# Dilated attention on eight cores: queries, probabilities and sums in the order of parity, residue modulo 16 and number

## What was changed

The queries in `QZ`, and with them the probabilities and the sums in `XY`, were in the order of positions (the sums split by parity). They are now ordered by parity, then by residue modulo 16, then by number (position divided by 16). The mask table is permuted on the host to match. The score matmuls of units 0 to 3 and 12 to 19 read queries without a step; those of units 4 to 11 read and write runs of 8 or 16 columns. The value matmuls read probabilities without a step. `QZ` copies from a step of 16 elements; `FM`, the closing product, reads with a step of 64 and writes with one of 2. The order of events, the number of instructions and their columns stay.

```diff
@@ -569,36 +569,58 @@
             kind, c, t0, nt = GTILES[g]
             return GPIECES.index((kind, c // 2 * 2)), 128 * (c % 2)
 
+        def by_residue(a):
+
+            return a.rearrange("p (i r z) -> p z r i", r=8, z=2)
+
+        def keys(hp, k0, step):
+            return KT[:, hp, sl(k0, 128, step)]
+
+        def queries(hp, r, i0, n):
+
+            v = QZ[hp % 2].rearrange("p e (r i) -> p e r i", r=16)
+            return v[:, :, r, i0:i0 + n]
+
+        def places(e, r, i0, n):
+            return XY[:, e].rearrange("p (r i) -> p r i", r=16)[:, r, i0:i0 + n]
+
+        def rq(r):
+
+            return 8 * (r % 2) + r // 2
+
         def unit_scores(u):
+
+            hp, i = u // 20, u % 20
+            every = slice(0, 16)
+            if i < 4:
+                return [(keys(hp, 4 * i + s, 16), queries(hp, slice(rq(4 * i + s), rq(4 * i + s) + 1), 0, 64), 128 * s, 64) for s in range(4)]
+            if i == 4:
+                return [(keys(hp, 1920, 1), queries(hp, every, 0, 8), 0, 128), (keys(hp, 2944, 1), queries(hp, every, 56, 8), 256, 128)]
+            if i < 12:
+                m = i - 5
+                return [(keys(hp, 2048 + 128 * m, 1), queries(hp, every, 8 * m, 16), 0, 256)]
+            r = i % 4
+            four = sl(rq(r), 4, 2)
+            if i < 16:
+                return [(keys(hp, 2048 + r, 4), queries(hp, four, 0, 64), 0, 256)]
+            return [(keys(hp, 2560 + r, 4), queries(hp, four, 32, 32), 0, 128), (keys(hp, 1536 + r, 4), queries(hp, four, 0, 32), 256, 128)]
+
+        def unit_values(u, e):
 
             i = u % 20
             if i < 4:
-                return [(sl(4 * i + s, 128, 16), sl(4 * i + s, 64, 16), 128 * s, 64) for s in range(4)]
+                return [(4 * i + s, slice(128 * s + 64 * e, 128 * s + 64 * e + 64), places(e, slice(rq(4 * i + s), rq(4 * i + s) + 1), 0, 64)) for s in range(4)]
+            half = [slice(0, 8), slice(8, 16)]
             if i == 4:
-                return [(slice(1920, 2048), slice(0, 128), 0, 128), (slice(2944, 3072), slice(896, 1024), 256, 128)]
+                return [(v, slice(c + 128 * e + 64 * par, c + 128 * e + 64 * par + 64), places(e, half[par], i0, 8)) for (v, c, i0) in ((16, 0, 0), (24, 256, 56)) for par in range(2)]
             if i < 12:
                 m = i - 5
-                return [(slice(2048 + 128 * m, 2176 + 128 * m), slice(128 * m, 128 * m + 256), 0, 256)]
+                return [(17 + m, slice(256 * e + 128 * par, 256 * e + 128 * par + 128), places(e, half[par], 8 * m, 16)) for par in range(2)]
             r = i % 4
+            four = sl(rq(r), 4, 2)
             if i < 16:
-                return [(sl(2048 + r, 128, 4), sl(r, 256, 4), 0, 256)]
-            return [(sl(2560 + r, 128, 4), sl(512 + r, 128, 4), 0, 128), (sl(1536 + r, 128, 4), sl(r, 128, 4), 256, 128)]
-
-        def unit_values(u, e):
-
-            i = u % 20
-            if i < 4:
-                return [(4 * i + s, slice(128 * s + 64 * e, 128 * s + 64 * e + 64), sl((s % 2) * 512 + (4 * i + s) // 2, 64, 8)) for s in range(4)]
-            if i == 4:
-                return [(v, sl(c + 128 * e + par, 64, 2), slice(512 * par + o, 512 * par + o + 64)) for (v, c, o) in ((16, 0, 0), (24, 256, 448)) for par in range(2)]
-            if i < 12:
-                m = i - 5
-                return [(17 + m, sl(256 * e + par, 128, 2), slice(512 * par + 64 * m, 512 * par + 64 * m + 128)) for par in range(2)]
-            r = i % 4
-            c = (r % 2) * 512 + r // 2
-            if i < 16:
-                return [(29 + r, slice(256 * e, 256 * e + 256), sl(c, 256, 2))]
-            return [(33 + r, slice(128 * e, 128 * e + 128), sl(c + 256, 128, 2)), (25 + r, slice(256 + 128 * e, 384 + 128 * e), sl(c, 128, 2))]
+                return [(29 + r, slice(256 * e, 256 * e + 256), places(e, four, 0, 64))]
+            return [(33 + r, slice(128 * e, 128 * e + 128), places(e, four, 32, 32)), (25 + r, slice(256 + 128 * e, 384 + 128 * e), places(e, four, 0, 32))]
 
         def unit_mask(u):
             i = u % 20
@@ -677,8 +699,8 @@
                     n = SLOT_OF['QK', u]
                     if n >= 2:
                         E.wait_ge(s_exp, n - 1)
-                    for kt, qs, c, nq in unit_scores(u):
-                        ins = E.matmul(out=ps_unit(u)[:, c:c + 2 * nq].rearrange("p (e q) -> p e q", e=2), lhsT=KT[:, hp, kt], rhs=QZ[hp % 2][:, :, qs], start=True, stop=True)
+                    for ks, qs, c, nq in unit_scores(u):
+                        ins = E.matmul(out=ps_unit(u)[:, c:c + 2 * nq].rearrange("p (e r i) -> p e r i", e=2, i=qs.shape[3]), lhsT=ks, rhs=qs, start=True, stop=True)
                     ins.then_inc(s_qk, 1)
                 elif ev[0] == 'PV':
                     u = ev[1]
@@ -694,8 +716,8 @@
                         E.wait_ge(s_vin[2], 48 * (hp + 1))
                     E.wait_ge(s_pt, u + 1)
                     for e in range(2):
-                        for n, (vt, pc, oc) in enumerate(unit_values(u, e)):
-                            ins = E.matmul(out=XY[:, e, oc], lhsT=Vt[:, vt, 64 * e:64 * e + 128], rhs=PTf[u % 3][:, pc], start=(u % 20 == 0 and n < 2), stop=False, skip_group_check=True)
+                        for n, (vt, pc, to) in enumerate(unit_values(u, e)):
+                            ins = E.matmul(out=to, lhsT=Vt[:, vt, 64 * e:64 * e + 128], rhs=PTf[u % 3][:, pc].rearrange("p (r i) -> p r i", i=to.shape[2]), start=(u % 20 == 0 and n < 2), stop=False, skip_group_check=True)
                     ins.then_inc(s_pv, 1)
                 elif ev[0] == 'G':
                     g, j0, j1 = ev[1], ev[2], ev[3]
@@ -1027,7 +1049,7 @@
             E.memset(QZ[0][64:128, 0], 0.0).then_inc(s_qz, 1)
             E.memset(QZ[0][0:64, 1], 0.0).then_inc(s_qz, 1)
             for h in range(2):
-                E.tensor_copy(out=QZ[0][64 * h:64 * h + 64, h], in_=QTA[64 * h:64 * h + 64, 0, 0:1024]).then_inc(s_qzc, 1)
+                E.tensor_copy(out=QZ[0][64 * h:64 * h + 64, h].rearrange("p (z r i) -> p z r i", z=2, r=8), in_=by_residue(QTA[64 * h:64 * h + 64, 0, 0:1024])).then_inc(s_qzc, 1)
             E.memset(KTsP.rearrange("p h t -> p (h t)"), 0.0).then_inc(s_qs, 1)
             E.wait_ge(s_qs, 2)
             for b in range(4):
@@ -1045,7 +1067,7 @@
                     else:
                         E.wait_ge(s_qk, SLOT_OF['QK', 20 * hp - 21] + 1)
                     for e in range(2):
-                        E.tensor_copy(out=QZ[hp % 2][64 * e:64 * e + 64, e], in_=QTA[64 * e:64 * e + 64, hp, 0:1024]).then_inc(s_qzc, 1)
+                        E.tensor_copy(out=QZ[hp % 2][64 * e:64 * e + 64, e].rearrange("p (z r i) -> p z r i", z=2, r=8), in_=by_residue(QTA[64 * e:64 * e + 64, hp, 0:1024])).then_inc(s_qzc, 1)
                 elif ev[0] == 'XC':
                     hp = ev[1]
                     E.wait_ge(s_pv, 20 * (hp + 1))
@@ -1062,7 +1084,8 @@
                     E.wait_ge(s_rd, hp + 1)
                     for par in range(2):
                         cs = slice(512 * par, 512 * par + 512)
-                        E.tensor_tensor(out=QTA[npp, hp, sl(par, 512, 2)], in0=XYc[e][npp, cs], in1=rD[npp, cs], op=ALU.mult).then_inc(s_fm, 1)
+                        E.tensor_tensor(out=QTA[npp, hp, sl(par, 512, 2)].rearrange("p (i r) -> p i r", r=8), in0=XYc[e][npp, cs].rearrange("p (r i) -> p i r", r=8),
+                                        in1=rD[npp, cs].rearrange("p (r i) -> p i r", r=8), op=ALU.mult).then_inc(s_fm, 1)
                 elif ev[0] == 'GY':
                     g = ev[1]
                     nt = GTILES[g][3]
@@ -1368,7 +1391,15 @@
     near = prev * float(valid[1920])
     far = prev[:, 0:64] * valid[16 * i][:, None]
     own = cur + cur * same
-    mt = np.concatenate([far] * 8 + [near, near, cur, cur] + [cur, prev] * 2 + [own, prev + same] * 2 + [own, own, near, near], axis=1)
+    def order(n):
+
+        return np.arange(n).reshape(n // 16, 8, 2).transpose(2, 1, 0).reshape(-1)
+
+    def order4(n):
+        return np.arange(n).reshape(n // 4, 4).T.reshape(-1)
+    o1, o2, o4, o8 = order(128), order(256), order4(128), order4(256)
+    mt = np.concatenate([far] * 8 + [near[:, o1]] * 2 + [cur[:, o1]] * 2 + [np.concatenate([cur, prev], axis=1)[:, o2]] * 2 +
+                        [np.concatenate([own, prev + same], axis=1)[:, o8]] * 2 + [own[:, o4]] * 2 + [near[:, o4]] * 2, axis=1)
     return tab.reshape(128, -1), np.ascontiguousarray(mt.astype(np.float32))
 
 ```

## The program it belongs to

```python
DILATIONS = ((128, 1), (512, 4), (2048, 16))

def _dilated_attention_prompt(q, k, v):
    ...
    for window, d in DILATIONS:
        qb, kb, vb = to_res(q), to_res(k), to_res(v)
        ...
        s = jnp.einsum('brnqhk,brnshk->brnhqs', qb, kcat) * scale
        ...
        p, lse = _softmax_lse(s, mask)
        o = jnp.einsum('brnhqs,brnshk->brnqhk', p, vcat)
        ...
    return _combine(outs, lses)
```

## Baseline

| | |
|---|---|
| time, median of 3 runs | 1114.93 us (1112.08 to 1218.64) |
| the profiled execution | 1117.22 us, its span 1115.7 us on the slowest core |
| spans of the 8 cores | 1105.2 to 1115.7 us |
| mean granted clock of TensorE | 0.969 to 0.977 of full speed |
| TensorE matmul busy | 998.0 us, 89% of the span |
| VectorE, ScalarE, GpSimd busy | 529.4, 452.9, 221.1 us |
| score matmuls (L681) | 296, 101.7 us busy |
| value matmuls (L698) | 736, 83.9 us busy |
| gate projection (L711) | 768, 145.0 us busy |
| the stretch from 619 to 1000 us, in the attention stage | TensorE busy 346.7 of 381 us, VectorE 201.8, ScalarE 209.4; DMA engines 75% busy |

### Its profile

How to read it: one execution, slowest core, us unless ns; L and a number is a source line. 1 busy time by engine, 2 the same in 40 slices (tenths; PEclk the granted TensorE clock), 3 DMA queues, 4 the chain that set the end, 5 groups by cost and what they waited for, 6 DMA issues and landing times.

```text
span 1115.7 us, 19397 instructions; the slowest of 8 cores (1105.2 to 1115.7 us)
## 1 busy us (share of the span) xinstructions
PE 998.0 (89%) x6320; PEld 540.6 (48%) x6320; DVE 529.4 (47%) x909; ACT 452.9 (41%) x791; POOL 221.1 (20%) x240
## 2 busy tenths in 40 slices
PE   1569998999999899988799979999899989899996
PEld 1334444455544343434465435666666656544442
DVE  2556312555566470168514765455545554523333
ACT  2444222444445222344312225666666666711111
POOL 1123201221143570022202530111112111100000
PEclk9989999999999899989899999999999999999998
DMA  9998012243354259800791943598979995534431
GB/s 216 201 205 168 31 57 84 89 147 109 110 153 141 80 86 207 174 3 1 115 180 19 130 70 70 101 165 159 167 138 165 178 171 116 109 120 166 155 127 52
DMA packets 105760, 137.68 MB, mean 123 GB/s; under 512 B 42416, under 2 KB 88752, under 8 KB 100240
## 3 DMA queue, kind: packets, MB, share of 16 engines
q0 software_dynamic: 45136, 55.62, 33.4%
q1 hardware_dynamic: 51248, 67.12, 20.8%
q10 hardware_dynamic: 9280, 13.70, 3.6%
HBM read 165.44 MB, written 26.54 MB: 172 GB/s over the span
## 4 chain that ended last, share of the span: by engine, by line
PE 66%; DMA 11%; DVE 7%; ACT 7%; issue 6%; ACTq 1%; POOL 0%; DVEq 0%; SPq 0%; POOLq 0%
PE ps L635 31%; PE ps L767 11%; PE ps L711 6%; DMA arena<-w_in 5%; PE ps L681 5%; PE ps L633 5%; PE ps L698 4%; DMA arena<-vscr 2%; DMA vscr<-arena 2%; PE ps L619 1%; ACT arena L867 1%; PE ps L645 1%; DVE arena L972 1%; DMA arena<-b_s 1%; DVE arena L988 1%
## 5 line engine op out<-in xcount | busy, mean ns | idle before, releaser
L635 PE MATMUL ps<-arena 128*128 128x512 bf16 (+1 forms) x2176 | 496.9, 386 | 31.0 <-DMA arena<-w_in 10.3
L635 PEld LDWEIGHTS ps<-arena 128*128 128x128 bf16 (+1 forms) x2176 | 210.1, 99 | 282.1 <-issue 53.4
L1165 POOL TENSOR_TENSOR arena<-arena 128x512 f32<-128x512 f32 (+1 forms) x68 | 101.3, 1489 | 310.9 <-ACT arena L809 309.2
L711 PE MATMUL ps<-arena 128*128 128x344 bf16 (+1 forms) x768 | 145.0, 317 | 1.6 <-DVE arena L1104 1.0
L867 ACT ACTIVATE arena<-ps 128x512 bf16<-128x512 f32 x160 | 93.9, 593 | 98.1 <-PE ps L681 95.7
L767 PE MATMUL ps<-arena 128*128 128x512 bf16 (+1 forms) x576 | 125.9, 382 | 5.0 <-DVE arena L1108 5.0
L958 DVE TENSOR_TENSOR arena<-arena 128x256 f32<-128x256 f32 (+1 forms) x68 | 67.9, 999 | 121.0 <-ACT arena L809 119.6
L1058 DVE TENSOR_TENSOR arena<-arena 128x512 bf16<-128x512 bf16 x160 | 67.4, 423 | 114.1 <-ACT arena L867 113.3
L681 PE MATMUL ps<-arena 128*128 128x128 bf16 (+2 forms) x296 | 101.7, 426 | 7.1 <-DVE arena L1030 3.7
L711 PEld LDWEIGHTS ps<-arena 128*128 128x128 bf16 x768 | 75.7, 102 | 52.5 <-issue 13.3
L796 ACT ACTIVATE arena<-ps 128x512 bf16<-128x512 bf16 (+1 forms) x68 | 39.0, 574 | 151.9 <-PE ps L645 148.6
(11 more groups left out here) (107 smaller groups left out, 857.7 us busy)
## 6 DMA issues: line engine op xcount, KB each, us to landing
arena<-w_in POOLq DMA_DIRECT2D x10, 2048.0 KB, 24.4
arena<-x_halo SPq DMA_DIRECT2D x16, 1024.0 KB, 8.7
arena<-x_own SPq DMA_DIRECT2D x16, 1024.0 KB, 6.5
vscr<-arena ACTq DMA_DIRECT2D x48, 192.0 KB, 2.2
arena<-w_in POOLq DMA_DIRECT2D x8, 1024.0 KB, 16.9
arena<-ckt POOLq DMA_DIRECT2D x16, 512.0 KB, 7.8
arena<-cvt POOLq DMA_DIRECT2D x16, 512.0 KB, 8.0
y_own<-arena SPq DMA_DIRECT2D x8, 1024.0 KB, 4.4
```

The lines of the kernel that those rows point to most:

```text
L635: ins = E.matmul(out=nbank(k)[0:nt, :], lhsT=xnT[:, j, t0:t0 + nt], rhs=W[:, j, :], start=(j == 0), stop=(j == 15))
L711: ins = E.matmul(out=gbank(g), lhsT=WG[w % 3][:, j, cs:cs + 128], rhs=xnT[:, j, t0:t0 + nt], start=(j == 0), stop=(j == 15))
L1165: E.tensor_tensor(out=rt_.rearrange("p (h f) -> p h f", h=8)[0:nt], in0=raw_.rearrange("p (h f) -> p h f", h=8)[0:nt], in1=C, op=ALU.mult) ...
```

## Timing with the edit

About level: a run takes 0.22% more time than it did.

The changed kernel took 1117.58 us (median of 20 runs) against 1115.27 us of the kernel before (20 runs): 1.0022 times the time before, 95% interval 1.0012 to 1.0031. Nothing was gained. Some executions of any kernel here are several per cent slower on one half of the cores, and every ratio leaves them out.

The account below looks back on a forecast made before the run. The prediction took TensorE, almost without a gap in the attention stage, to bound the kernel. 1115 - 54 (matmuls) + 14 (ScalarE) + 3 (copy) gave about 1078 us; it predicted 1077 us, range 1060 to 1099 us.

Parts of the forecast that it names:

- the closing product should change little: Attention stage, VectorE's product at the end of a head pair: expected to change little, with no term in the sum.
- 2 to 3 us for the copy: Query copy of 0.414 us loses its plain order, takes about 1.1 us, may hold up a mask or two.
- The matmuls' own saving: Attention stage: score and value matmuls without a step save 6.2 to 7.1 us a head pair, 50 to 57 us.
- The other way that I had named: Short runs read like step 16 (45 us), written like step 2 (13 us): about 1136 us; no chance of its own.
- a matmul that gets shorter moves the end: Attention stage, some 380 us: TensorE runs almost without a gap, so shorter matmuls shorten the kernel.
- 14 us for ScalarE: Between head pairs, about 1.8 us of gain per pair turns into longer TensorE waits for ScalarE, 14 us in all.
- as I had feared: Score matmuls: strided keys still loaded as weights, 128 columns each, so 0.5 to 0.72 us counted per unit.

## Review

### Why the prediction was wrong

**The forecast and the outcome.** I forecast 1077 us, 3.4% less, from score and value matmuls that get shorter because they read and write without a step. Measured was 1117.58 us against 1115.27 us, 0.2% more.

**The main cause.** VectorE's closing product multiplies the sums of a head pair by the reciprocals of their denominators. It now reads both with a step of 64 elements and went from 721 to 1274 ns; 32 of them stand in the attention stage ahead of the masks and gate products that release TensorE. Put into the kernel before, this read alone makes it 1.73% slower (interval 1.37 to 2.1%, about 19 us); with the query copy, which reads with a step of 16 and went from 414 to 1071 ns, it is 2.27% (about 25 us). The waits that VectorE ends on TensorE rose from 24.5 to 58.0 us. The changed kernel with the product alone put back to plain reads took 0.9898 times the time before instead of 1.0022, 14 us less, and with the copy put back too 0.9904, which is no further gain. So it took away the 1%, 11 us, that the matmuls' new order brings while all values are loaded. It is not the whole of the 40 us between forecast and outcome: both forms put back give 13 us of them, fewer loads of values another 18 (below), and 9 stay open.

**The step that failed.** I said that the closing product should change little and gave it no term in the sum, and counted 2 to 3 us for the copy. The product's term should have been 4 x 0.55 = 2.2 us a head pair, 18 us in all, and not nothing, near the 19 us that it cost on the kernel before: its write kept a step of 2, but its reads did not stay plain. The duration of the copy was right (I estimated 1.1 us, it took 1.07); its cost in time is unsure, some 6 us by the two runs on the kernel before and none by the two on the changed one. The Trainium skill, page "SBUF — State Buffer", section "Door 1: The DMA port swizzle", says that SBUF has lines of 16 bytes and that an access which moves to a new line pays. Steps of more than a line agree with it here: the product with 32-bit operands read at a step of 64 elements took 1.77 times as long, and four score matmuls of 128 columns took 1.14 us with two-byte queries read at a step of 16, 0.42 us without a step. The same section of the Trainium skill lets two-byte elements be read at a step of up to 8 without loss. The trace differs, and decides: at a step of 4 a score matmul of 512 columns took 0.61 us, without one 0.38.

**The step that was right.** The matmuls' own saving was sized well. I expected 6.2 to 7.1 us a head pair, 50 to 57 us. The busy time of the score matmuls went from 101.7 to 66.6 us and that of the value matmuls from 83.9 to 65.7, together 53.3 us less. TensorE's busy time as a whole, where overlapping matmuls count once, fell less, by 39.8 us (998.0 to 958.2); the gate projection's matmuls alone took 6.1 us more (below). Runs of 8 and 16 elements cost nothing that shows: a score matmul of 512 columns that reads in runs of 16 took 0.38 us, as with plain reads. The other way that I had named, in which such runs are read as slowly as a step of 16, did not happen.

**A second step that failed.** I said that a matmul that gets shorter moves the end, so that the saving, less 14 us for ScalarE and 3 for the copy, would be the gain. The loads of values had no term. With both VectorE forms put back, which leaves the saving in the matmuls, the kernel gained only 1%, since loads of the next pair's values now landed too late: they ended 2.2 to 17.3 us of waits on each core, up to 9.6 us at once. With these loads cut to 5 of 37 tiles from the second pair on, the waits for them went to zero and the kernel took 0.974 times the time before, 18 us less. Why they land late is not shown: the DMA engines were 75% busy in this stage before and 77% in the run with the late loads, and of the loads of values of neighbouring positions the slowest took 28 to 32 us on seven of the eight cores, against at most 17.7 us before. In the changed kernel itself such slow loads (27.5 to 29.6 us) and the waits for them (4.1 to 6.1 us) stand on three cores only, probably because VectorE's waits leave the loads more time. That would also explain why the effects do not add: 1% gained and 2.3% lost would be 1.3% slower, and 0.2% was measured. Neither the changed kernel as it stands nor the kernel before was run with few loads.

**ScalarE.** I had put 14 us on its work between two pairs, as a longer wait of TensorE. The waits that it ends on TensorE grew from 8.1 to 15.4 us, 7 us; those that end with VectorE's part of the same work, the copy of the sums, grew from 1.5 to 5.0 us.

**The clock.** TensorE stood idle for 34.3 us of the stretch from 625 to 1000 us before and for 73.9 us after. Its granted clock there fell from 0.97 to 0.93 on the slowest core (0.96 to 0.97 and 0.91 to 0.94 over all cores). If the rest is read as time at the lower of its two levels, 1.2 GHz instead of 2.4, that is 6% and 14% of 375 us, and TensorE works off half as much in it: I estimate 30 us more at the lower level (8% of 375 us), and half of that, 15 us, lost in work. By this estimate a wait costs more than its length. In the changed kernel, after a wait of 2.98 us, the granted clock was 0.50 while four gate matmuls took 1.31 us, which take 0.75 at a clock of 1.00, and the gate projection, whose code is the same, went from 145.0 to 151.1 us of busy time. The Trainium skill, page "TensorE: Matmul & The Clock Gate", section "Part 1: The HAM clock gate (the "warmup" mystery)", says that the throttled clock is the default and that activity releases it; this trace agrees, in that this slow stretch follows an idle one. How much of the loss is the clock's alone was not tried.

**What stays open.** With VectorE's forms put back and most value loads gone the kernel took 0.974 times the time before, where I had forecast 0.966. VectorE still ended some 37 us of waits there and ScalarE 17, against 24.5 and 8.1 before, probably as TensorE now reaches their results sooner. No run separated these.

### What to carry to other kernels

A new order of data moves the stride to whoever reads or writes at the edges; cost every such instruction by its own row with both its reads and its writes, also on an engine that is half idle. If the engine that paces a stage has others that release it every microsecond or two, a burst of 2 us on one of them is a wait for it. Before booking a gain on the paced engine, look at how much earlier its loads will have to land.

### What the runs showed of the hardware that I had not expected

- VectorE's product of two 64x512 f32 operands took 721 ns with plain reads and 1274 ns with both read at a step of 64 elements; its bf16 output had a step of 2 in both cases.
- A GpSimd copy of 64x4 elements (the sample rows, unchanged by the edit) went from a mean of 251 to 411 ns in the changed kernel; with VectorE's old forms it was 245 ns, with the new copy alone 288, and on the kernel before 366 ns with the new product alone and 443 with both new forms. The code of this GpSimd copy was the same in all of them, so it slows with VectorE's strided reads.
- Keys loaded as weights with a step of 16 elements did not hold up the matmuls at a granted clock of 1.00 as I had feared: four of 128 columns took 0.42 us in all, and the next instruction started 0.26 us after the first of them.
- A PSUM write in 16-element runs (value matmuls of 128 columns in groups of four, 0.39 us) was as fast as a plain one, while a step of 2 had cost 0.59 instead of 0.40 us.
